# Decoder trunk on eight cores: a third pooling buffer, half of the pooling moved to VectorE, row sums of squares as two bf16 terms

## The chip, the cores and the metric

The kernel runs on the 8 cores of one Trainium2 chip, each with one sequence of the batch; the cores don't talk to each other. The metric is the device time of one launch, in microseconds, of the slowest core. TensorE is called PE, VectorE DVE, ScalarE ACT, GpSimd POOL and SyncE SP in the profile.

## What is computed

Two layers (`DEPTH`) on x of 2048 tokens by 1024 features, in fp32, cut to what matters here:

```python
for layer in range(DEPTH):
    h = rms_norm(x, norm_mix_g[layer])        # x * rsqrt(mean(x*x, -1) + 1e-6) * g
    q, k, v, u, gates = jnp.split(h @ w_in[layer], splits, axis=-1)
    y_a = moba_attention(q, k, v) @ w_branch_a[layer]
    y_b = multiscale_pool(u, w_pool[layer], pool_scale[layer]) @ w_branch_b[layer]
    x = x + (g0 * y_a + g1 * y_b) @ w_out[layer]      # g0, g1 = sigmoid(gates)
    h = rms_norm(x, norm_ffn_g[layer])
    x = x + conv_gated_mlp(h, w_up[layer], conv_w[layer], conv_b[layer], w_down[layer])
return rms_norm(x, norm_final_g)
```

`multiscale_pool` cuts the 512 channels of u into 4 groups of 128. Group g takes, at each token, the mean over the last 2, 4, 8 or 16 tokens (fewer at the start of the sequence) minus the token itself, and then a 128 x 128 map. The attention has 8 heads of 64, with blocks of 256 keys; each query sees its own block and the 3 past blocks with the best gate.

## The kernel before

Everything lies transposed: features on the 128 partitions, tokens along the row, in 4 chunks (c) of 512 tokens. x stays on the chip in fp32 (`xs`), the normalised input in bf16 (`hs`). Each 128 x 512 result takes one of the 8 banks of PSUM (`bank(b)`). Weights come as 128-column tiles through a ring of 9 buffers, whose loads GpSimd issues (`refill`). Each engine's program is written out by hand, and the class `Engine` keeps the counts: `mark` names an instruction's end, `wait_ge` waits for a named one. Every engine works through its own queue strictly in order.

**The attention stretch** (`mixer`). After the q, k and v of the first pair of heads, all five engines walk one list, `orders[l]`, that `attention_order` makes before the launch. The attention is cut into 160 steps: pair m (4), chunk c (4), head h (2), then 2c + 2 pieces of scores. In step s PE issues the scores of step s + 1 (`S`), ACT the exponentials (`E`), then come other pieces of work whose time is due, and PE's products with the values of step s - 1 (`V`). The last piece of a head ends in `rec` and `atok` on VectorE. Between them PE gets quarters of projections (`Pq`, `Pk`, `Pv`, `Pu`: the next pair's q, k, v, and the pooling input u) in the two free banks 6 and 7, and VectorE the copies that empty these banks (`Oq`, `Ov`, `Ou`, ...) and the gate's work: `GA` (scores), `Ga`, `Gb`, `Gc` (ranks by comparisons), `GB` (copy of the transposed result). A bank is planned for a new quarter only after its emptying copy has been placed and `HOLD` steps have passed; at run time PE waits for that copy.

The pooling works in units: unit u is the u-th pair of group and chunk, in the order group 3 (window 16), 2 (8), 1 (4), 0 (2), four chunks each. `Ou` copies the projection into one of two buffers, `ub[:, u % 2]`, on VectorE. The rest runs on GpSimd: `Uhalo` takes over the last 16 columns of the previous chunk's buffer, `Uadd` (4, 3, 2 or 1 of them) adds the row to itself shifted by 1, 2, 4, 8, from `ub` to `tA` to `tB` and back, and `Umix` multiplies by 1 / window (`mean`), subtracts the token, and, in chunk 0, does the first 16 tokens again with their own counts (`t16`). There is one `tA` and one `tB` for all units, so the first `Uadd` of a unit waits for the end of the unit before (`Umixed`). Units 0 to 3 fall into pairs m = 0 and 1, units 4 and 5 into m = 2, units 6 to 15 into m = 3.

`attention_order` places what is due in the order projections' copies, gate, pooling (`RANK`), items of one kind in their own order, and keeps a planned load for each of two engines: every item adds its `COST`, every step takes `STEP` off, and a gate or pooling item waits while the load with it would pass 2.6:

```python
load["dve"] = max(0.0, load["dve"] - STEP) + 0.65 * (steps[s][4] and s > 0)
load["pool"] = max(0.0, load["pool"] - STEP)
```

**The row sums of the norms.** The output projection (`out_proj`: 8 matmuls of 512 columns for each of 8 groups m per chunk) and the last of three down passes (`down`, 7 matmuls per m) add to `xs` on VectorE (`residual`), and ACT squares the result at once (`square`, bf16). For the norm, the sum of squares over all 1024 features is wanted on every partition: a matmul with a matrix of ones (`stat`). GpSimd first adds squares 0 to 5 into `total` in fp32 (`sums`); PE then does one fp32 matmul on `total` and two bf16 ones on squares 6 and 7. For chunk c - 1 that is placed in PE's queue behind group m = 1 of chunk c (`between_norms`); ACT then takes the root (`root`) and VectorE scales chunk c - 1 into `hs`, two rows of 512 behind each of adds 2 to 5 (`scale_rows`). Chunk 3's row sum is placed behind the first projection of the next stage (in layer 1's mixer behind three, after the last norm at once). The first norm (n = 0) sums all eight squares on PE and is not touched.

## Time and profile before

| | us |
|---|---|
| median of 3 runs | 1905.35 (1904.38 to 1906.13) |
| the profiled execution, its own time | 1905.87 |
| its span, slowest core (core 4) | 1904.8 |
| spans of the 8 cores | 1900.5 to 1904.8 |
| granted clock of PE, the cores' means | 0.993 to 0.995 |

The median is the time to compare by. The profile is of one execution, and its span is 1.1 us shorter than its time. "Busy" of PE is a modelled figure: matmuls overlap, and what counts is the distance from one start to the next. A releaser behind an arrow is what ended an engine's idle time. The line numbers are those of the kernel before.

### The profile page before, as it was taken

To read this page: it belongs to the slowest core of one execution; us is meant where nothing else is said; L and a number is where in the kernel's file an instruction comes from. 1 tells how busy PE (TensorE), PEld (TensorE's weight loads), DVE (VectorE), ACT (ScalarE), POOL (GpSimd) and SP (SyncE) were. 2 spreads that over 40 slices of the span, in tenths; PEclk is the share of its full clock that TensorE was granted. 3 is DMA by queue.
4 is the path that set the end of the run, shared out by engine and by line. 5 is a ranking of instruction groups with operands and counts; after the bars stand their busy time and mean duration, and the time that the engine had idled before them with its cause. 6 is when DMAs were issued, how large, how long until landed. Compare 5 with 4: busy or idle time off the path is not lost.

```text
span 1904.8 us, 30740 instructions; the slowest of 8 cores (1900.5 to 1904.8 us)
## 1 busy us (share of the span) xinstructions
PE 1840.5 (97%) x11456; PEld 908.9 (48%) x11456; DVE 1082.6 (57%) x1435; ACT 840.3 (44%) x1004; POOL 600.3 (32%) x594
## 2 busy tenths in 40 slices
PE   5999899999999999999999998999999999999997
PEld 2666544444444444444456664444444444444443
DVE  4655423335777467567774444333467764775767
ACT  5677662223444044034447776522244421431444
POOL 1033580103434034134422228401143421431443
PEclk9999999999999999999999999999999999999999
DMA  8302112221322222222041121122222222122114
GB/s 221 61 16 40 29 18 34 36 48 17 56 33 44 39 35 35 44 34 40 11 68 24 23 36 29 26 34 46 38 24 49 39 39 39 32 41 45 32 25 177
DMA packets 56065, 83.74 MB, mean 44 GB/s; under 512 B 21728, under 2 KB 25952, under 8 KB 55904
## 3 DMA queue, kind: packets, MB, share of 16 engines
q0 software_dynamic: 33760, 60.42, 20.5%
q1 hardware_dynamic: 22160, 21.35, 3.8%
q8 instruction: 95, 1.56, 0.3%
q14 instruction: 50, 0.41, 0.1%
HBM read 129.57 MB, written 8.39 MB: 72 GB/s over the span
## 4 chain that ended last, share of the span: by engine, by line
PE 88%; POOL 4%; DVE 2%; issue 2%; ACT 1%; DMA 1%; SPq 1%; DVEq 0%; POOLq 0%; ACTq 0%
PE ps L592 49%; PE ps L785 15%; PE ps L770 6%; PE ps L647 5%; PE ps L741 3%; PE ps L748 3%; PE ps L599 3%; PE ps L667 3%; DMA xs<-xt 1%; POOL pooledT L506 1%; POOL tA L496 1%; PE ps L583 1%; POOL tB L496 1%; DVE hs L982 1%; POOL tA L503 1%
## 5 line engine op out<-in xcount | busy, mean ns | idle before, releaser
L592 PE MATMUL ps<-hs,ring 128*128 128x512 bf16 x4608 | 1049.3, 381 | 21.6 <-DVE ub L1060 7.0
L592 PEld LDWEIGHTS ps<-hs,ring 128*128 128x128 bf16 x4608 | 447.5, 98 | 556.4 <-issue 36.8
L887 ACT ACTIVATE Pt<-ps 128x1024 bf16<-128x1024 f32 x320 | 278.9, 894 | 108.1 <-PE ps L647 61.5
L436 POOL TENSOR_TENSOR hid<-tg,tv 128x1024 bf16<-128x1024 f32 x82 | 193.1, 2355 | 363.0 <-DVE tv L1161 363.0
L785 PE MATMUL ps<-hid,ring 128*128 128x512 bf16 x1408 | 305.8, 379 | 0.1
L1161 DVE SCALAR_TENSOR_TENSOR tg<-ps,pv,tg 128x1024 f32<-128x1024 f32 (+2 forms) x176 | 225.7, 1283 | 97.3 <-ACT tg L950 87.7
L1161 DVE SCALAR_TENSOR_TENSOR tv<-ps,pv,tv 128x1024 f32<-128x1024 f32 (+2 forms) x176 | 225.7, 1282 | 69.9 <-ACT tv L950 60.7
L950 ACT ACTIVATE tg<-ps,pv 128x1024 f32<-128x1024 f32 x88 | 105.8, 1203 | 323.0 <-PE ps L592 323.0
L785 PEld LDWEIGHTS ps<-hid,ring 128*128 128x128 bf16 x1408 | 137.5, 98 | 166.7 <-issue 2.0
L950 ACT ACTIVATE tv<-ps,pv 128x1024 f32<-128x1024 f32 x88 | 105.9, 1204 | 189.1 <-PE ps L592 189.1
L647 PE MATMUL ps<-qz,kz 72*128 72x512 bf16 (+3 forms) x640 | 177.7, 347 | 5.7 <-ACT Pt L887 4.5
L1117 DVE TENSOR_TENSOR s<-s,ps 128x512 f32<-128x512 f32 x64 | 44.0, 687 | 201.5 <-PE ps L748 201.5
L1170 DVE TENSOR_TENSOR xs<-xs,ps 128x512 f32<-128x512 f32 x128 | 86.8, 686 | 102.6 <-PE ps L785 102.5
L429 POOL DMA_DIRECT2D ring<-w_in x64 | 35.3, 556 | 344.0 <-PE ps L748 177.8
L848 ACT ACTIVATE sq<-xs 128x512 bf16<-128x512 f32 x128 | 80.0, 630 | 127.7 <-DVE xs L1131 127.6
L667 PEld LDWEIGHTS ps<-Vt,Pt 128*128 128x128 bf16 x2176 | 104.2, 98 | 54.9 <-issue 1.1
L1131 DVE TENSOR_TENSOR xs<-xs,ps 128x512 f32<-128x512 f32 x128 | 85.9, 682 | 64.3 <-PE ps L770 41.2
L667 PE MATMUL ps<-Vt,Pt 128*128 128x65 bf16 x2176 | 118.1, 194 | 0.0
L429 POOL DMA_DIRECT2D ring<-w_up x88 | 48.3, 549 | 203.9 <-PE ps L785 190.5
L770 PE MATMUL ps<-mergedT,ring 128*128 128x512 bf16 x512 | 111.8, 379 | 0.0
L924 ACT ACTIVATE s<-ps 128x512 f32<-128x512 f32 x64 | 38.2, 597 | 164.0 <-PE ps L592 164.0
L982 DVE SCALAR_TENSOR_TENSOR hs<-xs,pv,ps 128x512 bf16<-128x512 f32 x128 | 87.8, 740 | 33.4 <-ACT ps L841 33.4
(86 smaller groups left out, 1491.9 us busy)
## 6 DMA issues: line engine op xcount, KB each, us to landing
ring<-w_up POOLq DMA_DIRECT2D x88, 256.0 KB, 3.7
ring<-w_in POOLq DMA_DIRECT2D x64, 256.0 KB, 4.5
xs<-xt SPq DMA_DIRECT2D x16, 512.0 KB, 17.3
yt<-yst SPq DMA_DIRECT2D x16, 512.0 KB, 2.7
ring<-w_down POOLq DMA_DIRECT2D x32, 224.0 KB, 3.8
ring<-w_ab POOLq DMA_DIRECT2D x16, 256.0 KB, 5.6
ring<-w_out POOLq DMA_DIRECT2D x16, 256.0 KB, 4.9
ring<-w_down POOLq DMA_DIRECT2D x16, 256.0 KB, 4.0
```

Source lines behind the costliest of these rows:

```text
L436: g.tensor_tensor(hid[:, i - FPASS[p][0], hf * 1024:(hf + 1) * 1024], tg[:, hf, :], tv[:, hf, :], ALU.mult).then_inc(pool.sem, pool.mark(" ...
L592: ins = t.matmul(bank(b), w[:, kc, :], hs[:, c, kc, :], start=(kc == 0), stop=(kc == 7))
L647: ins = t.matmul(ps[:, a:a + w], kz[0:72, st, h, kt * 128:(kt + 1) * 128], qz[0:72, h, c * 512 + qo:c * 512 + qo + w], start=True, stop=no ...
L667: ins = t.matmul(bank(ob, j * 128, j * 128 + 65), Pt[:, pi, a:a + 128], Vt[:, st, kt, h, :], start=fresh, stop=(last if j >= 2 else kt == ...
L770: ins = t.matmul(bank(b), w[:, kc, :], mergedT[:, kc, chunk(c)], start=(kc == 0), stop=(kc == 7))
L785: ins = t.matmul(bank(b), w[:, kc, :], hid[:, kc, chunk(c)], start=(kc == 0), stop=(kc == hi - lo - 1))
L887: a.activation(Pt[:, pi, 0:w], ps[:, sl * 1024:sl * 1024 + w], AF.Exp, scale=0.125).then_inc(act.sem, act.mark("E", l, s))
L950: a.activation((tg, tv)[part][:, hf, :], ps[:, p0:p0 + 1024], AF.Identity, bias=pv[:, pb + PV_CB + col:pb + PV_CB + col + 1], scale=pv[:, ...
L982: v.scalar_tensor_tensor(out, xs[:, c, kc, :], pv[:, GCOL[n] + kc:GCOL[n] + kc + 1], bank(6 + c % 2), ALU.mult, ALU.mult).then_inc(dve.sem ...
L1131: v.tensor_tensor(xs[:, c, m, :], xs[:, c, m, :], bank(b), ALU.add).then_inc(dve.sem, dve.mark("add", n, c, m))
L1161: v.scalar_tensor_tensor(t[:, lo_t:], ps[:, p0 + lo_t - d:p0 + 1024 - d], pv[:, pb + col0 + col:pb + col0 + col + 1], t[:, lo_t:], ALU.mul ...
L1170: v.tensor_tensor(xs[:, c, m, :], xs[:, c, m, :], bank(DOWN_BANKS[k % 8]), ALU.add).then_inc(dve.sem, dve.mark("dadd", l, p, m, c))
```

## The change

- `ub` gets a third buffer. The copy of unit u into it waits for the end of unit u - 3 (before: u - 2), in the program and in the planner, which now keeps a planned end for each `Umix`.
- Units 8 to 15 (groups 1 and 0) do `Uhalo`, `Uadd` and `Umix` on VectorE. There, `Umix` is one instruction, multiply and subtract. The planner charges them to VectorE at 0.55 of their cost. `tA` and `tB` stay shared.
- `STEP` goes from 1.35 to 1.25.
- GpSimd adds squares 0 to 6 (chunks 0 to 2) or 0 to 4 (chunk 3), then writes `total` as two bf16 terms, the rounded value and what it leaves, into `parts` (where `tA` lies). `stat` does a bf16 matmul for each term and one for each square that is left: 3 or 5 matmuls, none in fp32.
- The row sum of chunk c - 1 stands behind group `STATS[c]`: m = 3, 3 and 2 of chunks 1, 2 and 3 (before: m = 1), and the scaling behind the groups after it: two rows each behind adds 4 to 7, in chunk 3 1, 2, 1, 2 and 2 rows behind adds 3 to 7.

The diff, cut where the same edit comes again (in GpSimd's part the index `u % 2` becomes `u % 3` throughout):

```diff
--- before.py
+++ after.py
@@ -49,9 +49,12 @@
 
 
 EVICT = 1
+SPLIT = 2
 HOLD = 2
+SUMMED = (6, 6, 6, 4)
+STATS = (9, 3, 3, 2)
 LAG_GB = 2
-STEP = 1.35
+STEP = 1.25
 RANK = {"O": 0, "G": 2, "U": 3}
 COST = {"Oq": 0.7, "Ok": 0.7, "Os": 0.7, "Ov": 0.7, "Ou": 0.7, "Uadd": 1.3, "Umix": 2.0, "Ga": 1.4, "Gb": 1.3, "Gc": 1.0, "GB": 0.9}
 
@@ -121,7 +124,7 @@
-    placed = set()
+    placed = {}
@@ -156,11 +159,12 @@
             if only is None and when > now or only is not None and (kind, args) != only:
                 continue
             room = {"G": 2.6, "U": 2.6}.get(kind[0], 99.0)
-            engine = "pool" if kind[0] == "U" else "dve"
-            if only is None and kind != "GB" and (kind[0] in full or load[engine] + COST.get(kind, 0.0) > room):
+            cost = COST.get(kind, 0.0) * (0.55 if kind[0] == "U" and args[0] < SPLIT else 1.0)
+            engine = "pool" if kind[0] == "U" and args[0] >= SPLIT else "dve"
+            if only is None and kind != "GB" and (kind[0] in full or load[engine] + cost > room):
                 full += kind[0]
                 continue
-            if kind == "Ou" and args[2] >= 2 and not {("Umix", args[2] - 2), ("Uhalo", args[2] - 1)} <= placed:
+            if kind == "Ou" and args[2] >= 3 and placed.get(("Umix", args[2] - 3), 1000000) > now + 40 * (only is not None):
                 continue
             if kind == "GB":
                 if not short(now, kind, args, only is not None):
@@ -168,10 +172,10 @@
             else:
                 order.append((kind,) + args)
                 if kind[0] == "U":
-                    placed.add((kind, args[2]))
+                    placed[kind, args[2]] = now + (load[engine] + cost) / STEP
                 if kind == "Gc":
                     waiting.append((now + LAG_GB, "GB", args))
-            load[engine] += COST.get(kind, 0.0)
+            load[engine] += cost
             waiting.remove(item)
             if kind in ("Oq", "Os", "Ov"):
                 empty[args[2]] = now + HOLD
@@ -315,13 +319,12 @@
-        onesf = pv[:, PV_ONE:PV_ONE + 128]
...
-                        ("P", 8192), ("atok", 2048), ("u", 4224), ("tA", 2112), ("tB", 2112),
+                        ("P", 8192), ("atok", 2048), ("u", 6336), ("tA", 2112), ("tB", 2112),
@@ -335,7 +338,7 @@
-        ub = at("ub", [128, 2, 528], F32, offs["u"])
+        ub = at("ub", [128, 3, 528], F32, offs["u"])
@@ -352,6 +355,7 @@
+        parts = at("parts", [128, 2, 512], BF16, offs["tA"])
@@ -440,20 +444,29 @@
 
                 refill(index[kind] + RING - loaded[0])
                 for c in range(NCH):
+                    last = SUMMED[c]
                     for kc in range(8):
                         if c == 3:
                             refill(1)
                         if kc == 1:
                             if c > 0:
-                                pool.wait_ge("stat", n, c - 1)
+                                pool.wait_ge("split", n, c - 1)
                             pool.wait_ge("sq", n, c, 1)
                             g.tensor_tensor(total[:, :], sq[:, c % 2, 0, :], sq[:, c % 2, 1, :], ALU.add).then_inc(
                                 pool.sem, pool.mark("sum", n, c, 1))
-                        if 2 <= kc <= 5:
+                        if 2 <= kc <= last:
                             pool.wait_ge("sq", n, c, kc)
                             pool.wait_ge("sum", n, c, kc - 1)
                             g.tensor_tensor(total[:, :], total[:, :], sq[:, c % 2, kc, :], ALU.add).then_inc(
                                 pool.sem, pool.mark("sum", n, c, kc))
+                        if kc == last:
+                            if c > 0:
+                                pool.wait_ge("stat", n, c - 1)
+                            pool.wait_ge("sum", n, c, last)
+                            g.tensor_copy(parts[:, 0, :], total[:, :]).then_inc(pool.sem, pool.mark("high", n, c))
+                            pool.wait_ge("high", n, c)
+                            g.tensor_tensor(parts[:, 1, :], total[:, :], parts[:, 0, :], ALU.subtract).then_inc(
+                                pool.sem, pool.mark("split", n, c))
 
             g.dma_start(out=cb[:, :], in_=cb_d).then_inc(cb_in, lands(cb_in, "cb"))
             pool.wait_ge("x", 0, 3)
@@ -474,17 +487,17 @@
-                    elif kind == "Uhalo":
+                    elif kind == "Uhalo" and item[1] >= SPLIT:
...
-                            g.memset(ub[:, u % 2, 0:16], 0.0).then_inc(pool.sem, pool.mark("Uhalo", l, u))
+                            g.memset(ub[:, u % 3, 0:16], 0.0).then_inc(pool.sem, pool.mark("Uhalo", l, u))
...
-                            g.tensor_copy(ub[:, u % 2, 0:16], ub[:, 1 - u % 2, 512:528]).then_inc(
+                            g.tensor_copy(ub[:, u % 3, 0:16], ub[:, (u - 1) % 3, 512:528]).then_inc(
...
-                    elif kind == "Uadd":
+                    elif kind == "Uadd" and item[1] >= SPLIT:
...
-                        src = (ub[:, u % 2, :], tA, tB)[0 if j == 0 else 1 + (j - 1) % 2]
+                        src = (ub[:, u % 3, :], tA, tB)[0 if j == 0 else 1 + (j - 1) % 2]
@@ -578,12 +591,13 @@
                         pe.wait_ge("sq", n, c, kc // 2)
                         ins = t.matmul(bank(b), ones, sq[:, c % 2, kc, :], start=(kc == 0), stop=(kc == 7))
                 else:
-                    pe.wait_ge("pv")
-                    pe.wait_ge("sum", n, c, 5)
-                    t.matmul(bank(b), onesf, total[:, :], start=True, stop=False)
-                    for kc in (6, 7):
-                        pe.wait_ge("sq", n, c, kc)
-                        ins = t.matmul(bank(b), ones, sq[:, c % 2, kc, :], start=False, stop=(kc == 7))
+                    pe.wait_ge("split", n, c)
+                    for k in range(2):
+                        ins = t.matmul(bank(b), ones, parts[:, k, :], start=(k == 0), stop=(k == 1 and SUMMED[c] == 7))
+                    if SUMMED[c] < 7:
+                        for kc in range(SUMMED[c] + 1, 8):
+                            pe.wait_ge("sq", n, c, kc)
+                            ins = t.matmul(bank(b), ones, sq[:, c % 2, kc, :], start=False, stop=(kc == 7))
                 ins.then_inc(pe.sem, pe.mark("stat", n, c))
 
             def project(w, n, c, b, lo=0, hi=8):
@@ -752,7 +766,7 @@
-                if m == 1 and c > 0:
+                if c > 0 and m == STATS[c]:
@@ -931,7 +945,7 @@
-                        if m == 1 and c > 0:
+                        if c > 0 and m == STATS[c]:
@@ -1054,10 +1068,45 @@
                     elif kind == "Ou" and item[5]:
                         g, c, u, b, on_dve = item[1:]
                         dve.wait_ge("Pu", l, g, c)
-                        if u >= 2:
-                            dve.wait_ge("Umixed", l, u - 2)
-                            dve.wait_ge("Uhalo", l, u - 1)
-                        v.tensor_copy(ub[:, u % 2, 16:528], bank(b)).then_inc(dve.sem, dve.mark("u", l, g, c))
+                        if u >= 3:
+                            dve.wait_ge("Umixed", l, u - 3)
+                            dve.wait_ge("Uhalo", l, u - 2)
+                        v.tensor_copy(ub[:, u % 3, 16:528], bank(b)).then_inc(dve.sem, dve.mark("u", l, g, c))
+                    elif kind == "Uhalo" and item[1] < SPLIT:
+                        m, c, u = item[1:]
+                        dve.wait_ge("u", l, m, c)
+                        if c == 0:
+                            v.memset(ub[:, u % 3, 0:16], 0.0).then_inc(dve.sem, dve.mark("Uhalo", l, u))
+                        else:
+                            v.tensor_copy(ub[:, u % 3, 0:16], ub[:, (u - 1) % 3, 512:528]).then_inc(
+                                dve.sem, dve.mark("Uhalo", l, u))
+                    elif kind == "Uadd" and item[1] < SPLIT:
+                        m, c, u, j, d = item[1:]
+                        src = (ub[:, u % 3, :], tA, tB)[0 if j == 0 else 1 + (j - 1) % 2]
+                        dst = (tA, tB)[j % 2]
+                        lo = 2 * d - 1
+                        if j == 0:
+                            dve.wait_ge("Uhalo", l, u)
+                            if u > 0:
+                                dve.wait_ge("Umixed", l, u - 1)
+                        else:
+                            dve.wait_ge("Uadd", l, u, j - 1)
+                        v.tensor_tensor(dst[:, lo:528], src[:, lo:528], src[:, lo - d:528 - d], ALU.add).then_inc(
+                            dve.sem, dve.mark("Uadd", l, u, j))
+                    elif kind == "Umix" and item[1] < SPLIT:
+                        m, c, u, j = item[1:]
+                        src = (tA, tB)[(j - 1) % 2]
+                        dve.wait_ge("Uadd", l, u, j - 1)
+                        v.scalar_tensor_tensor(pooledT[:, m, chunk(c)], src[:, 16:528], 1.0 / WINS[m], ub[:, u % 3, 16:528],
+                                               ALU.mult, ALU.subtract).then_inc(dve.sem, dve.mark("Umix", l, m, c))
+                        if c == 0:
+                            dve.wait_ge("pv")
+                            v.tensor_tensor(t16[:, :], src[:, 16:32], pv[:, PV_INVC + m * 16:PV_INVC + (m + 1) * 16],
+                                            ALU.mult).then_inc(dve.sem, dve.mark("t16", l, u))
+                            dve.wait_ge("t16", l, u)
+                            v.tensor_tensor(pooledT[:, m, 0:16], t16[:, :], ub[:, u % 3, 16:32], ALU.subtract).then_inc(
+                                dve.sem, dve.mark("Umix", l, m, c))
+                        table["Umixed", l, u] = table["Umix", l, m, c]
                     elif kind == "GA":
                         m, c, b = item[1:]
                         mi = pv[:, PV_MI + (c - 2) * 32:PV_MI + (c - 1) * 32].rearrange("p (j n) -> p j n", j=4)
@@ -1130,8 +1179,9 @@
-                        if 2 <= m <= 5 and c > 0:
-                            scale_rows(n, c - 1, 2 * m - 4, 2 * m - 2)
+                        if c > 0 and m > STATS[c]:
+                            k, n_left = m - STATS[c] - 1, 7 - STATS[c]
+                            scale_rows(n, c - 1, 8 * k // n_left, 8 * (k + 1) // n_left)
```

## Rows read from the trace of the kernel before

**Rows 1.** The page: head, busy shares, chain that ended last.

```profile
span 1904.8 us, 30740 instructions; the slowest of 8 cores (1900.5 to 1904.8 us)
...
PE 1840.5 (97%) x11456; PEld 908.9 (48%) x11456; DVE 1082.6 (57%) x1435; ACT 840.3 (44%) x1004; POOL 600.3 (32%) x594
...
PE 88%; POOL 4%; DVE 2%; issue 2%; ACT 1%; DMA 1%; SPq 1%; DVEq 0%; POOLq 0%; ACTq 0%
```

**Rows 2.** Busy us by stretch: PE, PEld, DVE, ACT, POOL; clock, DMA share, GB/s.

```profile
46.00:272.00 226.00, 213.03 (x2445) 134.81 (x2443) 108.68 (x227) 160.27 (x196) 92.99 (x103) 0.99 0.21 34
231.00:269.00 38.00, 30.51 (x321) 17.22 (x321) 7.28 (x17) 23.85 (x27) 33.95 (x39) 0.96 0.15 22
1160.30:1198.90 38.60, 30.73 (x323) 17.37 (x322) 7.67 (x17) 23.79 (x27) 34.26 (x39) 0.96 0.13 22
```

**Rows 3.** PE, layer 0: start, us, line, idle before.

```profile
235.60 2.72 PE L592 MATMUL ps<-hs,ring 128*128 128x512 bf16 x6 [4.51 <-DVE qz L1108]
238.12 0.47 PE L667 MATMUL ps<-Vt,Pt 128*128 128x65 bf16 x8
...
248.50 0.59 PE L592 MATMUL ps<-hs,ring 128*128 128x512 bf16 x2
```

**Rows 4.** The same in layer 1.

```profile
1163.96 2.72 PE L592 MATMUL ps<-hs,ring 128*128 128x512 bf16 x6 [3.61 <-DVE ub L1060]
...
1176.88 0.59 PE L592 MATMUL ps<-hs,ring 128*128 128x512 bf16 x2
```

**Rows 5.** VectorE in order of time, layer 0.

```profile
215.77 1.78 DVE L1078 TENSOR_TENSOR cE<-gm 128x512 bf16<-128x512 f32 x1
...
223.14 1.10 DVE L1078 TENSOR_TENSOR cE<-gm 128x512 bf16<-128x512 f32 x1
...
233.86 0.69 DVE L1060 COPY ub<-ps 128x512 f32<-128x512 f32 x1 [4.67 <-POOL ub L483]
...
235.48 0.18 DVE L1031 RECIPROCAL rec<-ps 128x4 f32<-128x4 f32 x1
235.77 0.42 DVE L1035 TENSOR_TENSOR atok<-ps,rec 128x256 bf16<-128x256 f32 x1
```

**Rows 6.** GpSimd, the last instruction of unit 7, layer 0 and layer 1.

```profile
239.17 1.27 POOL L506 TENSOR_TENSOR pooledT<-tB,ub 128x512 bf16<-128x512 f32 x1
...
1168.42 1.27 POOL L506 TENSOR_TENSOR pooledT<-tB,ub 128x512 bf16<-128x512 f32 x1
```

**Rows 7.** PE around the first row sum on fp32.

```profile
457.10 1.02 PE L583 MATMUL ps<-total,pv 128*128 128x512 f32 x2
457.96 0.59 PE L586 MATMUL ps<-sq,cbs 128*128 128x512 bf16 x2
458.39 2.32 PE L770 MATMUL ps<-mergedT,ring 128*128 128x512 bf16 x10
```

**Rows 8.** All engines in the last down pass of layer 0.

```profile
936.75 0.68 DVE L1131 TENSOR_TENSOR xs<-xs,ps 128x512 f32<-128x512 f32 x1
...
938.35 1.16 POOL L455 TENSOR_TENSOR total<-total,sq 128x512 f32<-128x512 f32 x1 [0.76 <-ACT sq L848]
938.66 1.88 DVE L1131 TENSOR_TENSOR xs<-xs,ps 128x512 f32<-128x512 f32 x3
...
941.76 12.25 PE L785 MATMUL ps<-hid,ring 128*128 128x512 bf16 x56
...
943.54 0.69 DVE L1131 TENSOR_TENSOR xs<-xs,ps 128x512 f32<-128x512 f32 x1 [2.11 <-PE ps L785]
...
965.41 2.96 PE L592 MATMUL ps<-hs,ring 128*128 128x512 bf16 x13 [1.04 <-DVE xs L1131]
```

**Rows 9.** Groups by line and shape: busy us, mean ns, idle before.

```profile
L982 DVE SCALAR_TENSOR_TENSOR hs<-xs,pv,ps 128x512 bf16<-128x512 f32 x128 | 87.8, 740 | 33.4 <-ACT ps L841 33.4
...
L1123 DVE TENSOR_TENSOR mergedT<-s,s 128x512 bf16<-128x512 f32 x64 | 44.3, 692 | 7.0 <-DVE s L1120 0.5
...
L503 POOL TENSOR_SCALAR tA<-tB 128x512 f32<-128x512 f32 x16 | 25.0, 1561 | 2.6 <-POOL tB L496 2.6
```

More of the change, by code:

```diff
@@ L497, in pool_program @@
                             pool.sem, pool.mark("Uadd", l, u, j))
-                    elif kind == "Umix":
+                    elif kind == "Umix" and item[1] >= SPLIT:
                         m, c, u, j = item[1:]
@@ L505, in pool_program @@
                         pool.wait_ge("mean", l, u)
-                        g.tensor_tensor(pooledT[:, m, chunk(c)], mean[:, 16:528], ub[:, u % 2, 16:528],
+                        g.tensor_tensor(pooledT[:, m, chunk(c)], mean[:, 16:528], ub[:, u % 3, 16:528],
                                         ALU.subtract).then_inc(pool.sem, pool.mark("Umix", l, m, c))
@@ L512, in pool_program @@
                             pool.wait_ge("t16", l, u)
-                            g.tensor_tensor(pooledT[:, m, 0:16], t16[:, :], ub[:, u % 2, 16:32], ALU.subtract).then_inc(
+                            g.tensor_tensor(pooledT[:, m, 0:16], t16[:, :], ub[:, u % 3, 16:32], ALU.subtract).then_inc(
                                 pool.sem, pool.mark("Umix", l, m, c))
@@ L904, in mixer @@
                             act.wait_ge("Uhalo", l, u - 1)
-                        a.activation(ub[:, u % 2, 16:528], bank(b), AF.Copy).then_inc(
+                        a.activation(ub[:, u % 3, 16:528], bank(b), AF.Copy).then_inc(
                             act.sem, act.mark("u", l, g, c))
```

## The prediction

> **What bounds the kernel now.** I read the page first: TensorE (PE) is busy 97% of 1904.8 us and carries 88% of the chain that ended last, while VectorE and GpSimd are busy 57% and 32% [rows 1]. So a microsecond counts only if it leaves PE's own queue or fills a hole in it. GpSimd's 4% of the chain says that such holes exist behind it. Busy time by stretch finds them. Over the whole attention stretch of layer 0, PE is idle 226.00 - 213.03 = 13.0 us, and 38.00 - 30.51 = 7.5 of these lie between 231 and 269 us; in layer 1 the same part has 38.60 - 30.73 = 7.9 [rows 2]. There GpSimd is busy 34 of 38 us and VectorE 7 to 8, so the slow engine works and the fast one waits. PE's order of time shows one long hole in each layer (4.51 and 3.61 us) and three short ones behind it [rows 3, 4]. VectorE's order tells why: its copy of unit 8 into `ub` waits 4.67 us for GpSimd, because `ub` has two buffers, and the gate copy that PE needs stands behind it [rows 5]. GpSimd, whose queue has next to no pause there [rows 2], ends unit 7 at 239.17 + 1.27 = 240.44 [rows 6]. Unit u is the u-th pair of group and chunk, in the order group 3, 2, 1, 0, so units 8 to 15 are groups 1 and 0.
>
> The second place is the row sum `stat`. Its fp32 matmul (two records) holds PE for 457.96 - 457.10 = 0.86 us and the two bf16 ones for 0.43, 0.215 each [rows 7]. PE never pauses around it, so this is PE time in full.
>
> **The row sums, 16 of them on this path (norms 1 to 4, four chunks).** Before, each is 0.86 + 0.43 = 1.29 us of PE. After, chunks 0 to 2 need two matmuls for the two terms and one for square 7: 3 x 0.215 = 0.645, a saving of 0.645. Chunk 3 needs 2 + 3 matmuls: 1.075, a saving of 0.215. The very last one follows a PE that is already waiting, so I count 12 x 0.645 + 3 x 0.215 = 8.4 us.
>
> GpSimd adds one sum of 1.16 (chunk 3: one less), a copy to bf16 and a subtraction. The copy isn't in the trace: between 1.16 (an add [rows 8]) and 1.56 (the tensor-scalar [rows 9]); I take 1.27, as the other operation that writes 512 bf16, the pooling subtraction [rows 6], and the same for the new subtraction. With two gaps of 0.1 that makes 2.7. Does PE wait for it? In the down pass an m takes PE 7 x 0.215 = 1.51, but VectorE needs 938.66 - 936.75 = 1.91 for an add with two rows of scaling [rows 8]. The scaling now stands behind adds 4 to 7, so add 6 is 2 x 0.4 = 0.8 late. An add starts 943.54 - 941.76 - 1.51 = 0.27 behind its matmuls, and the GpSimd sum 938.35 - 936.75 = 1.60 behind the add [rows 8]. The second term is thus ready 0.27 + 0.8 + 1.60 + 1.16 + 2.7 = 6.5 us after matmul group 6 of its chunk. Where `STATS` is 3, PE asks for it five groups later (7.55 us): no wait, 1.0 to spare. For chunk 2 `STATS[3]` is 2, four groups, 6.04: a wait of 0.5 (0.4 to 0.8 by the bounds of the copy), in two down passes: -1.0. In the output projections a group takes 8 x 0.215 = 1.72, the lateness is 0.4, and four groups are 6.9 against 6.1: hidden. For chunk 3 the term is ready before the first projection of the next stage has ended.
>
> A gain falls off beside it: PE now waits 1.04 us at the start of layer 1's mixer for add 6 of chunk 3 [rows 8], late because two rows of scaling follow each of adds 2 to 5. With 1, 2, 1, 2, 2 rows behind adds 3 to 7, add 6 is only about 0.2 late and the wait goes: +1.0. VectorE's scaling for chunk 2 ends later, but its reader comes four projections later. Row sums together: 8.4 - 1.0 + 1.0 = 8.4 us.
>
> **The pooling.** Units 0 to 7 stay on GpSimd as they are. Units 8 to 15 move to VectorE. Cost there: an add of 527 fp32 is nearest to 0.69 (two SBUF inputs, 512 wide), the fused multiply-subtract to 0.74 [rows 9], with 0.08 to start after the one before; the small ones about 0.2 + 0.1 (a reciprocal of 4 elements is 0.18 [rows 5]). So a group 1 unit is 0.3 + 2 x 0.77 + 0.82 = 2.7, group 0 1.9, and with their `ub` copies of 0.69 the eight make 24 us, beside 7.3 that VectorE does between 231 and 269 [rows 2]. It has room.
>
> With three buffers the copy of unit 8 needs unit 5 only, so the 4.67 wait and PE's 4.51 behind it go. But what is late next? The scratch tiles `tA` and `tB` are still shared, and the first add of unit 8 waits for `Umixed` of unit 7, on the other engine. GpSimd has no pause before it, so that is 240.44, wherever the queue puts the add. I worked the planner's loads: at 1.25 per step, unit 7's `Umix` is placed at step 135, and unit 8's first add in the same step, since the loads of the two engines are separate. PE's value matmuls of step 133 stand at 238.12 [rows 3], which without the long hole and its slow clock (below) is 232.4, so with 1.04 us a step (the ten steps to 248.50 take 10.4) step 135 comes at about 234.5. So VectorE stops for about 6 us, with the work of heads, `ub` copies and all of units 8 and 9 behind. PE runs on until it needs a bank that VectorE hasn't emptied: unit 12's projection at step 143 takes the bank of unit 10, whose copy stands behind unit 8 (2 x 0.77 + 0.82 + 0.6 for the first tokens = 2.96), unit 9's edge copy and two adds (0.3 + 1.54), one head's end (0.71 [rows 5]) and itself (0.69 and gap): 6.2 us, so 246.7. PE without its present long hole would be there at 248.50 - 4.51 - 1.23 = 242.8, where 1.23 is what the slow clock took (six matmuls in 238.12 - 235.60 = 2.52 in place of 1.29 [rows 3], granted clock 0.96 in the stretch [rows 2]). A new hole of 3.9 us. In layer 1 unit 7 ends at 1168.42 + 1.27 = 1169.69 [rows 6], unit 10's copy then at 1175.9, and PE is there at 1176.88 - 3.61 - 1.23 = 1172.0 [rows 4]: 3.9 again. That is as long as the holes after which the clock fell to 1.2 GHz, so I leave its 1.2 in. After it a unit costs VectorE 2.7 + 0.7 + a share of heads, about 3.8 us, and PE's plan gives it four steps, 4.2, so the three short holes go. Gain: (7.5 - 3.9) + (7.9 - 3.9) = 7.6 us.
>
> A VectorE add may be slower while GpSimd works: one comparison of the gate took 1.78 in place of 1.10 beside it [rows 5]. The Trainium skill, "GPSIMD Engine Reference", section "1. Specifications", says that GpSimd shares its SBUF interfaces with VectorE and meets contention from VectorE instructions with two SBUF inputs, which these adds are; the trace agrees, by that row. Here the wait for unit 7 itself keeps them apart: GpSimd has no pooling left when the adds run. The same page, section "3.1", has GpSimd's fp32 add 1.96 times as long as VectorE's; an estimate from its ratio would make a VectorE add 0.54 where the row says 0.69, and the new hole about 3.3.
>
> **Sum.** 8.4 + 7.6 = 16.0 us off the profiled execution's 1905.9: 1889.9. That execution lies 0.5 above the median of the runs, so 1889.4.
>
> **The rivals.**
> - The hole is hidden whole (0.15). VectorE reaches unit 10's copy before PE asks, if GpSimd ends unit 7 some 4 us sooner. For it: some of GpSimd's work before 231 may have been stretched by the gate's comparisons beside it, as these were by it. Against: GpSimd has no pause to give back, and its instructions stay. It gives 2 x (3.9 + 1.2) more: 1879.
> - The hole stays as long as now (0.17). VectorE is 7 us behind at one point, and if a head's `rec` or a bank asked for earlier meets that, PE stops earlier and again: pooling gains nothing, 1897. For it: the planner's times ignore the dependence across engines.
> - The terms come late (0.05): the copy and subtraction in two slow pieces of 2.0, so all 12 early row sums wait about 0.5 or more: -6, 1895.
> - Slower (0.04): contention of the two engines, or any stretching of the adds, makes VectorE the bound for the rest of the attention. A unit has 3.8 us of work in 4.2. Eight units in two layers pass their excess e to PE: the gain of 16 is gone from 16 e = 16, at 5.2 us for a unit. Every add at the 1.78 of that comparison makes a unit 0.3 + 2 x 1.86 + 0.82 + 0.7 + 0.4 = 5.9, and 16 x 1.7 = 27 us are lost: 1916. Against: the adds run when GpSimd's pooling is done.
>
> **How the numbers follow.** My forecast has 0.59, with its own range of 1885 to 1894 (the hole between 2 and 6 us, the waits of the row sums between 0 and 2). Across the cases I reach down to the hidden hole and up to the one that stays: 1879 to 1898. A measurement tells 0.2% (3.8 us) from no change. Every case but the slower one ends below 1901.5; two of the bad ones together would end about there. So faster 0.93, same 0.03, slower 0.04.
>
> **What would show it.** PE's row-sum line on fp32 gone, with its 32 records, and bf16 ones at 0.215 in its place; no 4.67 wait of `ub` copies for GpSimd, but one wait of about 6 us of VectorE's first group 1 add for GpSimd's `Umix`, and one PE hole of about 3.9 us per layer in front of unit 12's projection; PE waits of 0.5 for GpSimd in the two down passes, before the third row sum; no 1.04 at the mixer's start. I am wrong if the hole is near 0 or near 8, if other row sums wait, or if VectorE's adds take over 1.2 us.

## The result and the profile after

The changed kernel takes 1888.02 and 1888.13 us where the kernel before, on the same chip, takes 1904.38 to 1906.47: a ratio of 0.9908 (0.9889 to 0.9927), 17.5 us less. Forecast were 1889.4 us, 16.0 less. Executions in which the cores of one die, or of both, ran at a lower clock are left out of this and all later figures. The profiled execution took 1888.13 us; its eight spans are 1884.1 to 1887.1 us, the slowest is core 7.

The page after (head, busy shares, chain that ended last, against [rows 1]):

```profile
span 1887.1 us, 30745 instructions; the slowest of 8 cores (1884.1 to 1887.1 us)
...
PE 1830.9 (97%) x11448; PEld 906.0 (48%) x11448; DVE 1114.8 (59%) x1499; ACT 840.7 (45%) x1004; POOL 563.7 (30%) x554
...
PE 90%; DVE 3%; POOL 2%; issue 2%; ACT 2%; DMA 1%; SPq 0%; DVEq 0%; POOLq 0%; ACTq 0%
```

VectorE gained 32 us of work and GpSimd lost 37, and the chain now crosses GpSimd for 2% instead of 4%.

PE in order of time, after: a row sum of the output projection (against [rows 7]), and the third row sum of the first down pass with the start of layer 1's mixer behind it (against [rows 8]):

```profile
456.16 0.59 PE L596 MATMUL ps<-parts,cbs 128*128 128x512 bf16 x2
456.59 0.38 PE L600 MATMUL ps<-sq,cbs 128*128 128x512 bf16 x1
456.80 13.98 PE L784 MATMUL ps<-mergedT,ring 128*128 128x512 bf16 x64
...
946.02 0.59 PE L596 MATMUL ps<-parts,cbs 128*128 128x512 bf16 x2 [0.23 <-POOL parts L468]
946.45 0.38 PE L600 MATMUL ps<-sq,cbs 128*128 128x512 bf16 x1
946.66 7.72 PE L799 MATMUL ps<-hid,ring 128*128 128x512 bf16 x35
954.22 2.11 PE L606 MATMUL ps<-hs,ring 128*128 128x512 bf16 x9
```

A row sum now holds PE for 456.80 - 456.16 = 0.64 us. The third one of the down pass waits 0.23 us for the second term, and the mixer starts with no pause in place of the 1.04.

VectorE in order of time, after (against [rows 5]), from its last copy before the first group 1 unit:

```profile
232.31 0.69 DVE L1074 COPY ub<-ps 128x512 f32<-128x512 f32 x1 [0.96 <-POOL ub L496]
232.96 0.07 DVE L1079 MEMSET ub<- 128x16 f32 x1
238.98 0.71 DVE L1094 TENSOR_TENSOR tA<-ub 128x527 f32<-128x527 f32 x1 [5.96 <-POOL pooledT L519]
239.80 0.71 DVE L1094 TENSOR_TENSOR tB<-tA 128x525 f32<-128x525 f32 x1
240.61 0.69 DVE L1100 SCALAR_TENSOR_TENSOR pooledT<-tB,ub 128x512 bf16<-128x512 f32 x1
...
243.98 0.68 DVE L1074 COPY ub<-ps 128x512 f32<-128x512 f32 x1
```

And PE behind it (against [rows 3]); three quarters of unit 12's projection follow the hole, at 244.80, 246.90 and 248.72, the fourth is at 250.82:

```profile
240.30 0.59 PE L661 MATMUL ps<-qz,kz 72*128 72x512 bf16 x2
244.80 1.01 PE L606 MATMUL ps<-hs,ring 128*128 128x512 bf16 x2 [3.91 <-DVE ub L1074]
...
246.90 1.06 PE L606 MATMUL ps<-hs,ring 128*128 128x512 bf16 x2
...
250.82 0.60 PE L606 MATMUL ps<-hs,ring 128*128 128x512 bf16 x2
```

The wait of 4.67 us of a `ub` copy is gone. In its place VectorE's first add of unit 8 waits 5.96 us for the end of unit 7; unit 10's copy stands behind, and PE has one hole of 3.91 us (layer 1: 3.90). What is larger than forecast comes after it: a pair of 512-column matmuls takes 1.01 to 1.06 us until 250 us, where the one at 250.82 takes 0.60 again.

Where the 17.7 us between the two spans lie (PE's start of each part in core 4 before and core 7 after):

| part | before | after | change |
|---|---|---|---|
| start to first scores | 62.45 | 60.95 | -1.50 |
| rest of layer 0's mixer | 207.05 | 204.15 | -2.90 |
| rest of layer 1's mixer | 228.29 | 224.34 | -3.95 |
| output projections to chunk 3's row sum | 60.98, 60.97 | 58.92, 58.92 | -2.06, -2.05 |
| from there to the first of the three down passes | 114.19, 112.66 | 112.19, 112.44 | -2.00, -0.22 |
| last down pass to chunk 3's row sum (layer 0, layer 1) | 58.66, 53.59 | 55.93, 51.67 | -2.73, -1.92 |
| end | 11.35 | 12.86 | +1.51 |

The parts not shown differ by 0.1 us at most. Between these two cores the pooling thus brought 6.85 us, the row sums 8.76. The first and the last line nearly cancel.

Two cores of the same program differ too, so here are the means of all eight cores, before and after. The spans are 16.8 us shorter (1902.8 and 1886.0). The mixers are 3.6 and 4.1 us shorter, the output projections 2.05 each, the last down passes 2.7 and 1.9. The start is the same within 0.1 us, the end 0.65 longer. The stretch from chunk 3's row sum to the first down pass is 0.53 and 0.42 us shorter, not 2.00 and 0.22.

### The profile page after: what moved, and what is told of

Its sections match the earlier page's. It is cut to its first block, busy times and chain, and to the rows that moved or that the text cites. A ratio compares the mean times of both kernels' runs of the same rounds, so it can differ in the third digit from the quotient of the medians.

```text
span 1887.1 us, 30745 instructions; the slowest of 8 cores (1884.1 to 1887.1 us)
## 1 busy us (share of the span) xinstructions
PE 1830.9 (97%) x11448; PEld 906.0 (48%) x11448; DVE 1114.8 (59%) x1499; ACT 840.7 (45%) x1004; POOL 563.7 (30%) x554
## 3 DMA queue, kind: packets, MB, share of 16 engines
q8 instruction: 95, 1.56, 0.3%
## 4 chain that ended last, share of the span: by engine, by line
PE 90%; DVE 3%; POOL 2%; issue 2%; ACT 2%; DMA 1%; SPq 0%; DVEq 0%; POOLq 0%; ACTq 0%
PE ps L606 50%; PE ps L799 15%; PE ps L784 6%; PE ps L661 6%; PE ps L755 3%; PE ps L762 3%; PE ps L681 3%; PE ps L613 3%; DMA xs<-xt 1%; PE ps L665 1%; ACT Pt L901 1%; DVE tg L1211 1%; DVE hs L996 1%; POOL tA L509 0%; DVE yst L996 0%
```

## The experiments

Each kernel is the changed one with one edit, but the first two, which are the kernel before with one half of the change. Ratios are against the kernel before, on the same chip.

**The row sums alone.**

```diff
+SUMMED = (6, 6, 6, 4)
+STATS = (9, 3, 3, 2)
+        parts = at("parts", [128, 2, 512], BF16, offs["tA"])
```
(with the edits of `sums`, `stat`, `between_norms` and the scaling; pooling as before)

> Row sums alone changed, pooling as before. Theory (PE pays 0.86 us for the fp32 matmul, 0.215 for each bf16 one): 0.645 us less in each of 12 row sums, about 0.2 in the others, the 1.04 us wait at layer 1's mixer gone, waits of 0.2 to 0.5 in two down passes: 8 us less, about 1897.5; the four holes behind the pooling stay as they were. Rival (the fp32 matmul hid behind something, and all of the change's 17 us is the pooling's): 1904 or more.

Measured: 1897.16 to 1898.15, ratio 0.9952 (0.9935 to 0.9969). PE keeps its old holes of 4.51, 1.34 and 1.12 us (layer 1: 3.62, 1.39, 1.12). The row sums are half of the gain, and nothing of the pooling moves with them.

**The pooling alone.**

```diff
+SPLIT = 2
-STEP = 1.35
+STEP = 1.25
-        ub = at("ub", [128, 2, 528], F32, offs["u"])
+        ub = at("ub", [128, 3, 528], F32, offs["u"])
```
(with the `Uhalo`, `Uadd` and `Umix` of VectorE and the planner's edits)

> Pooling alone changed (three buffers, groups 0 and 1 on VectorE, the step of 1.25), row sums as before. Theory: one hole of 3.9 us per layer before unit 12's projection in place of four, and a slow clock of some 6 us after it in place of 3: 6 to 7 us less than before, about 1899; the 1.04 us wait at the mixer stays. Rival (the two parts together do less or more than their sum, because the row sums' GpSimd work meets the pooling): 1895 or less, or 1903 or more.

Measured: 1897.64 to 1899.43, ratio 0.9957 (0.9939 to 0.9974). PE has one hole of 3.93 us in each layer, at 245.75 and 1170.31, and the 1.04 at the mixer's start stays. The two halves add up, within intervals of 0.2% each: 0.48% + 0.43% = 0.91% against the 0.92% of both. So neither hides the other, and the removed wait of 1.04 belongs to the row sums.

**The third buffer, with all units on GpSimd.**

```diff
-SPLIT = 2
+SPLIT = 0
```

> The changed kernel, but all pooling units stay on GpSimd; three buffers, the step of 1.25 and the new row sums are kept. Theory: GpSimd's 60 us of pooling from 210 us on don't fit before the gates at 265 us, so PE waits for it in sum about as long as before (7 to 8 us a layer, at other places, some of it at the gates' first row): 1893 to 1897, against 1888. Rival (the third buffer alone is the gain, the move to VectorE is not needed): 1888, holes of 4 us or less.

Measured: 1899.57 to 1901.77, ratio 0.9970 (0.9957 to 0.9983): slower than expected, and slower than the row sums alone with their 0.9952, so that buffer and pace without the move lose some 3.4 us. The buffer delays the wait and doesn't remove it: the bill comes at the end of the mixer, where PE needs the last units. The trace of this kernel, first PE and then VectorE and GpSimd:

```profile
270.69 1.01 PE L734 MATMUL ps<-pooledT,wpl 128*128 128x512 bf16 x2 [5.13 <-POOL ub L496]
```
```profile
270.79 0.69 DVE L1074 COPY ub<-ps 128x512 f32<-128x512 f32 x1 [4.24 <-POOL ub L496]
```
```profile
265.88 1.06 POOL L509 TENSOR_TENSOR tA<-ub 128x527 f32<-128x527 f32 x1
267.10 1.49 POOL L516 TENSOR_SCALAR tB<-tA 128x512 f32<-128x512 f32 x1 [0.16 <-POOL tA L509]
268.74 1.26 POOL L519 TENSOR_TENSOR pooledT<-tB,ub 128x512 bf16<-128x512 f32 x1
```

In layer 0 PE's holes on this core are 0.88, 1.56 and 5.13 us. With the buffer alone GpSimd's rate remains the limit. How much of the loss is the buffer's and how much that of the pace of 1.25, which this kernel keeps, was not separated.

**Scratch of its own for VectorE.** The forecast had VectorE stop because `tA` and `tB` are shared. Here its units use two other tiles, so the first add needs nothing of GpSimd, and the adds run beside GpSimd's unit 7: at once a test of the wait and of contention.

```diff
+        tC = at("tC", [128, 528], F32, offs["kz"])
+        tD = at("tD", [128, 528], F32, offs["kz"] + 2112)
-                        src = (ub[:, u % 3, :], tA, tB)[0 if j == 0 else 1 + (j - 1) % 2]
-                        dst = (tA, tB)[j % 2]
+                        src = (ub[:, u % 3, :], tC, tD)[0 if j == 0 else 1 + (j - 1) % 2]
+                        dst = (tC, tD)[j % 2]
```
(and the first add of unit 8 waits for PE's scores of step 119 in place of unit 7's end)

> The changed kernel, but VectorE's units have scratch rows of their own (in a part of kz that is dead by then), so unit 8 no longer waits for GpSimd's unit 7. Theory: the 3.9 us hole goes and with it the clock at 1.2 GHz behind it (2.3 to 2.9 us): 6.4 us a layer, about 1875; VectorE's first adds now run beside GpSimd's, and may take 0.8 to 1.2 us in place of 0.71. Rival A (the hole goes, but the slow clock has another cause and stays): 1880. Rival B (VectorE is too far behind by itself, or the copy of unit 10, which still waits for unit 7, makes a hole as long): 1888.

Measured: 1879.22 and 1880.44, ratio 0.9859 (0.9835 to 0.9883), 9 us less than the changed kernel, where the theory had 13. The hole shrinks to 0.84 and 0.83 us and the clock after it is 1.00, so the time is rival A's and its reason is not. The two mixers are 10.8 us shorter (mean of the eight cores); 1.5 us come back at the start of the feed-forward, where the clock was lower more often (last section). And the adds are no longer at their own pace. VectorE and GpSimd of this kernel in the same stretch:

```profile
234.37 0.85 DVE L1098 TENSOR_TENSOR tC<-ub 128x527 f32<-128x527 f32 x1
235.32 1.38 DVE L1098 TENSOR_TENSOR tD<-tC 128x525 f32<-128x525 f32 x1
236.80 1.36 DVE L1104 SCALAR_TENSOR_TENSOR pooledT<-tD,ub 128x512 bf16<-128x512 f32 x1
...
239.94 1.59 DVE L1098 TENSOR_TENSOR tD<-tC 128x525 f32<-128x525 f32 x1
...
242.14 0.68 DVE L1076 COPY ub<-ps 128x512 f32<-128x512 f32 x1
```
```profile
233.59 1.06 POOL L511 TENSOR_TENSOR tA<-ub 128x527 f32<-128x527 f32 x1
234.80 1.34 POOL L511 TENSOR_TENSOR tB<-tA 128x525 f32<-128x525 f32 x1
236.28 1.33 POOL L511 TENSOR_TENSOR tA<-tB 128x521 f32<-128x521 f32 x1
237.77 1.74 POOL L518 TENSOR_SCALAR tB<-tA 128x512 f32<-128x512 f32 x1 [0.16 <-POOL tA L511]
```

An add of 0.71 us takes 1.38 and 1.59, GpSimd's add of 1.06 takes 1.34, its scaling of 1.49 takes 1.74. In the changed kernel the wait keeps the two apart, as forecast, and the same adds take 0.71. The Trainium skill, "GPSIMD Engine Reference", section "1. Specifications", says that GpSimd shares its SBUF interfaces with VectorE, with contention from VectorE instructions that have two SBUF inputs; this trace agrees, by the 0.71 that became 1.38 and 1.59.

**And a fourth buffer.**

```diff
+        ux = at("ux", [128, 528], F32, offs["kz"] + 4224)
+        def slot(u):
+            k = u % 3 if u < 8 else (3, 2, 0, 1)[u % 4]
+            return ux[:, :] if k == 3 else ub[:, k, :]
```
(and from unit 8 on a copy waits for the end of unit u - 4)

> Own scratch rows for VectorE, and its units rotate through four buffers (the fourth also in the dead part of kz), so unit 10's copy needs nothing that GpSimd still works on. Theory (the last 0.84 us hole is the lateness of unit 10's copy, which the scratch version had at 242.14): VectorE's queue up to that copy shrinks only by its waits, and the hole goes or halves: 1 to 2 us less than the scratch version, 1878 to 1879. Rival (the stretching of VectorE's adds beside GpSimd's alone makes the hole): 0.84 stays, 1880.

Measured: 1879.00 to 1879.29, ratio 0.9862 (0.9845 to 0.9879). The holes stay at 0.83 us, though no buffer is short any more, and unit 10's copy starts at 240.92: what is left of the hole is the work ahead of that copy, the stretched adds among it. The rival's time and hole.

**Unit 9 held back behind unit 10's copy** (with scratch and fourth buffer).

```diff
+            if kind[0] == "U" and args[2] == 9 and now < 139:
+                full += "U"
+                continue
```

> The version with the fourth buffer, and the planner holds unit 9's work back until unit 10's copy is placed (step 139), so that copy stands ahead of unit 9's two stretched adds. Theory (a PE hole is the lateness of the copy that empties its bank, so it goes when that copy stands earlier in VectorE's queue): the 0.83 us holes go, 2 us less, about 1877. Rival (VectorE is behind by its whole load beside GpSimd, the hole moves to the next unit): 1879.

Measured: 1878.71 to 1880.00, ratio 0.9855 (0.9841 to 0.9870). The hole of 0.83 us in front of unit 12's projection is gone, as the theory has it, and one of 0.24 us stands in front of unit 13's, so a part of it moved, as the rival has it. The mixers are 0.5 and 0.6 us shorter than with the fourth buffer alone; in the time this doesn't show, and 1879 is the rival's time, not the theory's 1877.

**Only the queue's order: unit 8's first add behind unit 10's copy.** This tests whether the hole is the length of what stands behind the waiting add. Tiles, buffers and engines are those of the changed kernel.

```diff
+            if kind == "Uadd" and args[2] == 8 and now < 140:
+                full += "U"
+                continue
```

> The changed kernel (shared tA and tB, three buffers), and the planner only places unit 8's first add at step 140, behind unit 10's copy. Nothing is computed sooner, VectorE still starts unit 8 when GpSimd ends unit 7. Theory (the 3.9 us hole is what stands behind the waiting add, not the wait): it goes, about 1.5 and 0.8 us of holes come in front of units 13 and 14, too short for the slow clock; some 4 us a layer less than the change, 1880. Rival (VectorE idles for the same 6 us, so the same time is lost later): 1886 to 1888.

Measured: 1879.85 to 1881.18, ratio 0.9863 (0.9844 to 0.9883). With the shared `tA` kept, the holes of 3.9 us are gone. VectorE of this kernel, and PE's only pause of that place, in front of unit 13's projection:

```profile
237.95 0.42 DVE L1052 TENSOR_TENSOR atok<-ps,rec 128x256 bf16<-128x256 f32 x1 [0.17 <-DVE rec L1048]
240.39 0.69 DVE L1077 COPY ub<-ps 128x512 f32<-128x512 f32 x1 [2.02 <-POOL pooledT L522]
241.00 0.70 DVE L1097 TENSOR_TENSOR tA<-ub 128x527 f32<-128x527 f32 x1
```
```profile
246.99 0.59 PE L609 MATMUL ps<-hs,ring 128*128 128x512 bf16 x2 [0.44 <-DVE ub L1077]
```

So VectorE still waits for unit 7's end (unit 10's copy needs that buffer too), but only 2.02 us at this place, and with the copy first in line. The two mixers are 11.6 us shorter than in the changed kernel (mean of the eight cores). Three lines in the planner are worth as much as the scratch rows, with or without the fourth buffer.

**The planner's pace.**

```diff
-STEP = 1.25
+STEP = 1.35
```

> The changed kernel with the planner's step at 1.35 as before. Theory (the hole is set by GpSimd's end of unit 7 and VectorE's queue behind it, not by the planner's pace): the same within 1 us, 1888, the hole 3.5 to 4.5. Rival (the slower pace of the plan is part of the gain): 1891 or more, other holes.

Measured: 1893.62 to 1895.43, ratio 0.9945 (0.9925 to 0.9964): the rival's time; the theory missed. VectorE and PE of this kernel:

```profile
229.97 0.07 DVE L1079 MEMSET ub<- 128x16 f32 x1
239.05 0.71 DVE L1094 TENSOR_TENSOR tA<-ub 128x527 f32<-128x527 f32 x1 [9.01 <-POOL pooledT L519]
...
241.66 0.69 DVE L1074 COPY ub<-ps 128x512 f32<-128x512 f32 x1
```
```profile
242.50 1.01 PE L606 MATMUL ps<-hs,ring 128*128 128x512 bf16 x2 [5.65 <-DVE ub L1074]
```

The add starts when it did (239.05 against 238.98), since the wait it meets is the same; but the planner puts it one step earlier, ahead of unit 9's copy, which in the changed kernel started at 232.31. Now that copy runs at 241.66 and PE stops a unit earlier, for 5.65 us. This costs the two mixers 3.3 us (mean of the eight cores). The rest of the 6 us lies at the start of the feed-forward, behind a hole of 2.17 us that is as long as in the changed kernel: the clock behind it was lower in 11 of 16 cases, against 2 of 16 (last section). The queue's order is not shown to make that part.

With the pace of 1.35, the third buffer and the move bring nothing that can be told from the row sums alone (0.9945 against 0.9952). What they bring hangs on where the copies stand.

**Two buffers, units 8 to 15 on VectorE.**

```diff
-        ub = at("ub", [128, 3, 528], F32, offs["u"])
+        ub = at("ub", [128, 2, 528], F32, offs["u"])
```
(with `u - 3` back to `u - 2` in the waits, and the planner placing a unit's adds after its copy)

> The changed kernel with two pooling buffers (the planner's condition as in the kernel before, and a unit's work placed behind its copy). Theory (unit 9's copy then stands behind unit 8's adds, which wait for GpSimd's unit 7, and PE needs its bank a unit earlier): one hole of 5 to 6 us in place of 3.9 in each layer: 1891 to 1892. Rival (the third buffer is what takes the holes away, the move alone gives nothing): 1897.

Measured: 1893.60 to 1894.52, ratio 0.9940 (0.9921 to 0.9960). Instead of one hole there are two, 2.33 and 3.62 us (layer 1: 2.33 and 2.14) on the slowest core; on the others the second is between 0.58 and 3.62: the old wait of a copy (4.69 us on VectorE) and the new one of the add (4.33) both stand in the queue. Against the row sums alone (0.9952) the move without the buffer gains 0.12% and the buffer without the move loses 0.18%, both within the intervals of about 0.2%; both together gain 0.44%, which is clear of them. They need each other.

**The sum of seven squares as one fp32 matmul.**

```diff
-                    pe.wait_ge("split", n, c)
-                    for k in range(2):
-                        ins = t.matmul(bank(b), ones, parts[:, k, :], start=(k == 0), stop=(k == 1 and SUMMED[c] == 7))
+                    pe.wait_ge("pv")
+                    pe.wait_ge("sum", n, c, SUMMED[c])
+                    ins = t.matmul(bank(b), onesf, total[:, :], start=True, stop=False)
```
(GpSimd's copy and subtraction are gone with it)

> The changed kernel with the same sums of seven (five in chunk 3) and the same places, but the sum goes to PE as one fp32 matmul in place of two bf16 terms. Theory (0.86 against 0.43 us of PE, 15 times on its path, and the waits of 0.2 to 0.5 for the terms gone): 5.5 to 6.5 us more than the change, about 1894. Rival (the gain came from the seventh square and the later places, the fp32 passes were hidden): 1888 to 1889.

Measured: 1893.33 and 1893.63, ratio 0.9937 (0.9913 to 0.9961), 5.4 us over the changed kernel, where 15 x 0.43 = 6.45 were expected from one fp32 matmul of 0.86 in place of two bf16 of 0.43, less the waits of 0.23 and 0.52 that go: 5.7. The holes stay at 3.91 and 3.90. The split is worth some 60% of the row sums' 9 us. The rest, 3.7, is what the seventh square (12 x 0.215 = 2.6) and the wait of 1.04 add up to; these two were not taken apart.

**The row sums as early as before.**

```diff
-STATS = (9, 3, 3, 2)
+STATS = (9, 1, 1, 1)
```

> The changed kernel with the row sum placed behind group m = 1 again (STATS 1, 1, 1), the terms as in the change. Theory: without the lateness of the adds, and with the copy to bf16 at 0.61 us as traced, the second term is ready about 5.0 us after group 6; three groups later is 5.2 us in the output projection (no wait) and 4.5 in the down pass (0.5 us wait, six times), and the 1.04 us at layer 1's mixer is back in part: 3 to 4 us more, 1891 to 1892. Rival (the later place is not needed): 1888.

Measured: 1898.77 to 1901.89, ratio 0.9968 (0.9954 to 0.9981), some 10 us more than was expected. PE in the first down pass of this kernel:

```profile
925.44 0.59 PE L596 MATMUL ps<-parts,cbs 128*128 128x512 bf16 x2 [2.19 <-POOL parts L468]
...
939.21 0.59 PE L596 MATMUL ps<-parts,cbs 128*128 128x512 bf16 x2 [0.88 <-POOL parts L468]
...
952.83 0.59 PE L596 MATMUL ps<-parts,cbs 128*128 128x512 bf16 x2 [0.72 <-POOL parts L468]
```

The waits are 3.8 us in the first down pass and 4.4 for the same three of the second (2.20, 0.89, 1.31); these two passes are 4.1 and 4.3 us longer than in the changed kernel, where the waits are 0.23 and 0.52. 3.4 us more lie at the start of the two feed-forwards and come from the clock: behind the hole of 2.17 us there it was lower in 15 of 16 cases, against 2 of 16 in the changed kernel. Whether the edit has a part in that is not shown (last section). The output projections are 0.2 and 0.7 us longer, where no wait was expected. The dearest wait is that of chunk 0, which the forecast's chain for `STATS` left out, as it has no scaling ahead: there VectorE is busy with the feed-forward's gate until 913.46 and makes its first five adds to `xs` in a row, so GpSimd starts its six adds late and works them off without a pause, 6.35 us for five:

```profile
915.61 1.15 POOL L455 TENSOR_TENSOR total<-sq 128x512 f32<-128x512 bf16 x1 [6.40 <-ACT sq L862]
916.90 6.35 POOL L460 TENSOR_TENSOR total<-total,sq 128x512 f32<-128x512 f32 x5
923.38 0.61 POOL L466 CAST parts<-total 128x512 bf16<-128x512 f32 x1
924.14 1.15 POOL L468 TENSOR_TENSOR parts<-total,parts 128x512 bf16<-128x512 f32 x1
```

The row sum's later place is thus a part of the change that carries some 9 us: 8.4 in the last down passes, 0.9 in the output projections.

## Why the prediction came out as it did

**The price of a row sum: right.** 0.64 us where 0.645 was forecast, no fp32 record left, and the half run alone took 1897.57 with the old holes in place. In the output projections three row sums brought 2.06 and 2.05 us, 3 x 0.645 = 1.94 by the forecast.

**The terms' lateness: the wait nearly right, one of its parts wrong.** The copy took 0.61 us, not 1.27, and below the bound of 1.16 that I had drawn from the add; the subtraction 1.16. By my own chain the second term would then be 0.8 us sooner and no wait left. There were waits of 0.23 and 0.52 us, so square 6 came later than I had it. VectorE in the chunk of the first of these waits:

```profile
936.83 0.69 DVE L1180 TENSOR_TENSOR xs<-xs,ps 128x512 f32<-128x512 f32 x1 [1.12 <-PE ps L799]
937.83 1.41 DVE L996 SCALAR_TENSOR_TENSOR hs<-xs,pv,ps 128x512 bf16<-128x512 f32 x2 [0.31 <-ACT ps L855]
939.15 0.68 DVE L1180 TENSOR_TENSOR xs<-xs,ps 128x512 f32<-128x512 f32 x1
...
941.06 0.68 DVE L1180 TENSOR_TENSOR xs<-xs,ps 128x512 f32<-128x512 f32 x1
```

These are adds 4, 5 and 6, and the pair of scaled rows behind add 4. The pair first waits 0.31 us for ScalarE's root of the row sum before, so add 5 starts 2.32 us behind add 4, not 1.91. I had left this wait out of the chain, 0.4 us. Two errors cancelled: two terms too dear, one wait too few.

**The wait of 1.04 at layer 1's mixer: right.** It went with the row sums and stayed with the pooling alone.

**VectorE's stop and PE's hole: right, in place, cause and size.** 5.96 us (about 6), adds at 0.71 (0.69), PE 3.91 and 3.90 in front of unit 12's projection (3.9), unit 10's copy behind it. Against the forecast's clock times of 242.8 and 246.7, PE stops and goes on 2 us sooner; both moved alike, 1.5 us of it by a shorter start on this core. That the shared `tA` makes it is shown by the kernel with scratch of its own.

**"That is 240.44, wherever the queue puts the add": true of the add behind a wait, and beside the point for PE.** What the wait costs is what stands behind the add, and that the queue's order decides: the same wait gave 5.65 us of hole with unit 9's copy behind, 3.91 with unit 10's, 0.44 with neither. The prediction priced the one order that it had worked out, and rightly. But in the expectation for the kernel with 1.35 I treated the pace as without effect, since the wait stays the same, and that missed: 3.3 us in the mixers, 6 in the time.

**The slow clock behind the hole: the term that was mis-sized.** I kept 1.2 us, read from the core of [rows 3], and it was 3.0 and 2.4. The granted clock in the 6 us behind the long hole of layer 0, in cores 4 and 0 of the kernel before and then in cores 7 and 3 of the changed one:

```profile
235.60:241.60 6.00, 6.00 (x52) 3.17 (x53) 1.19 (x3) 2.22 (x3) 5.40 (x6) 0.78 0.12 25
```
```profile
234.04:240.04 6.00, 6.00 (x33) 2.97 (x33) 0.91 (x2) 1.03 (x2) 5.26 (x7) 0.54 0.13 25
```
```profile
244.80:250.80 6.00, 6.00 (x30) 2.74 (x31) 5.27 (x12) 2.05 (x2) 0.00 (x0) 0.50 0.00 0
```
```profile
243.79:249.79 6.00, 6.00 (x43) 3.06 (x44) 5.27 (x12) 3.00 (x3) 0.00 (x0) 0.72 0.00 0
```

The columns are window, its length, the busy time of PE, its weight loads, VectorE, ScalarE and GpSimd, the granted clock, the DMA share and GB/s. A granted clock of 0.50 is the lower of its two levels, 1.2 GHz in place of 2.4. At 0.50 6 us give 3.0 us of work, at 0.78 4.7. In the kernel before the hole was longer and the loss on core 4 smaller; but core 4 was the mildest of eight (0.54 to 0.78 in layer 0). After, the 16 holes of 3.90 to 3.92 us of the eight cores are followed by 0.50 to 0.72. So the clock falls behind each such hole on every core, and how deep it stands in the next 6 us differs from core to core with the same program. I had taken one draw for the price. By the clock in the 6 us behind the long hole, the mean loss of the eight cores was 2.3 us (layer 1: 1.7) before and is 2.4 (2.2) after.

**Why the sum held all the same.** In layer 0 the stretch up to unit 12's projection got 2.1 us shorter (forecast 1.8, as 4.51 + 1.23 - 3.9), and the rest up to the pooled matmuls 0.7: the short holes gave back 3.6 (3.0) and the clock took 2.9 by PE's start times, not 1.2. In layer 1 it is 1.3 (0.9) and 2.4: 4.7 given back (4.3), 2.3 taken. With 0.3 ahead of these stretches the pooling brought 6.85 us for the 7.6 of the forecast. The row sums brought 8.76 in the parts of the table, where 7.8 of the forecast's 8.4 lie (chunk 3's three savings of 0.2 fall into the parts behind). The 2.0 us at layer 0's feed-forward were in no term. 0.2 of them is chunk 3's row sum and 0.35 a hole of 2.52 us that is 2.17 now; it is 2.17 with the pooling alone and 2.52 with the row sums alone, so it came with the pooling. The other 1.4 are no gain of the change: the clock fell behind that hole on two cores of eight before, cores 1 and 4, and on two after, cores 1 and 3, and the table compares core 4 with core 7.

That pooling came so near rests on a cancellation. The price of 1.2 was too low before as well as after (2.3 and 1.7 against 2.4 and 2.2 as means), and the forecast used it on both sides, so it fell out of the difference. Over the eight cores the mixers are 3.6 + 4.1 = 7.7 us shorter, for 7.6 forecast. The mean of the eight spans fell by 16.8 us in all.

**The rivals.** The hole was not hidden, and not as long as before. Contention exists, and at 1.38 to 1.59 us for an add it comes near what the slower rival supposed; it didn't act because GpSimd had no pooling left while VectorE added (0.00 us busy in the 6 us behind the hole, against VectorE's 5.27). The row that the prediction read for it understates it: GpSimd is at work beside the 1.10 us comparison too. Alone that comparison takes 0.68.

## What to carry to other kernels

A wait at the head of an in-order queue costs what stands behind it: before buying a buffer, list what the waiting instruction holds up and try to put the copies that free someone else's bank ahead of it. Here that gave as much as more scratch, without its contention. A third buffer in front of an engine that is too slow moves its bill to the end of the stretch. And a cost that comes from the clock is to be read on all eight cores before it goes into a sum.

## What was not expected of the hardware

- A GpSimd copy of 128x512 from fp32 to bf16 takes 0.61 us, half of the subtraction with the same output (1.16) and 0.4 of the tensor-scalar (1.49).
- VectorE's adds with two SBUF inputs double beside GpSimd's (0.71 to 1.38 and 1.59), GpSimd's grow by a quarter (1.06 to 1.34).
- The size of this depends on what GpSimd does. In the kernel before, the gate's comparison of `gm` with itself (128x512, two SBUF inputs) takes 0.68 us in the 8 cases where GpSimd is idle, 1.09 to 1.10 in the 4 beside its tensor-scalar, and 1.75 to 1.78 in the 4 beside mostly its adds and subtractions. One of the 8, against [rows 5]:

```profile
64.97 0.68 DVE L1078 TENSOR_TENSOR cE<-gm 128x512 bf16<-128x512 f32 x1
```

- The same hole of 2.17 us at the start of the feed-forward is sometimes followed by a lower clock and sometimes not. Two cores of one execution of the kernel with the reordered queue:

```profile
506.73:512.73 6.00, 6.00 (x21) 2.35 (x22) 3.55 (x3) 2.20 (x2) 2.35 (x1) 0.72 0.59 90
```
```profile
505.30:511.30 6.00, 6.00 (x28) 2.74 (x29) 4.88 (x4) 2.77 (x3) 2.35 (x1) 1.00 0.50 87
```

  In that execution 11 of the 16 holes of this kind are followed by 0.72, in the changed kernel's 2 of 16, with the pooling alone 2, with scratch 9, with the row sums early 15. At 1.7 us each, twice in a run, that is up to 3.4 us of the slowest core. Each kernel has one profiled execution, so whether these counts belong to the kernel or to the execution stays open, and a difference in time of under 3 us between two of these kernels tells nothing of their edits.
